# Who evicts the second half of a depthwise convolution: ScalarE, or VectorE with ScalarE's square behind it

**Trace summary.** One profiled execution on the slowest core, in us unless ns is written; L12 is line 12 of the kernel. 1 busy time (PEld: TensorE's weight loads), 2 busy tenths in 40 slices (PEclk: granted clock), 3 DMA queues, 4 the chain that ended last, 5 costly groups with the idle time before them and its releaser, 6 DMA issues.

```text
span 1473.7 us, 25459 instructions; the slowest of 8 cores (1466.9 to 1473.7 us)
## 1 busy us (share of the span) xinstructions
PE 1384.7 (94%) x9666; PEld 934.5 (63%) x9666; DVE 956.1 (65%) x1607; ACT 781.1 (53%) x1378; POOL 164.1 (11%) x284
## 2 busy tenths in 40 slices
PE   4999579999999999999899999999999999999996
PEld 2667346666666666666566666666666666666676
DVE  4555568687832587862378768758876237979656
ACT  1445565877720577850155345338786008676345
POOL 2000111111100111110001110111111001121100
PEclk9999899999999999999999999999999999999998
DMA  9464233744445344445424543534445454575423
GB/s 139 54 118 143 70 104 49 117 82 72 72 68 79 50 78 78 74 78 79 73 44 65 79 72 58 79 66 80 78 72 86 71 88 75 95 129 106 80 47 78
DMA packets 76964, 118.88 MB, mean 81 GB/s; under 512 B 5520, under 2 KB 40128, under 8 KB 76848
## 3 DMA queue, kind: packets, MB, share of 16 engines
q0 software_dynamic: 59696, 99.82, 42.7%
q1 hardware_dynamic: 17152, 17.44, 5.0%
HBM read 200.21 MB, written 8.39 MB: 142 GB/s over the span
## 4 chain that ended last, share of the span: by engine, by line
PE 72%; DVE 14%; ACT 5%; issue 4%; SPq 3%; DMA 2%; POOL 0%; DVEq 0%; ACTq 0%; POOLq 0%
PE ps L431 50%; PE ps L648 15%; DVE hr L1101 3%; SPq L1592 3%; PE ps L688 2%; DVE hr L1104 2%; DMA hb<-xT 2%; PE ps L554 1%; PE ps L494 1%; DVE arena L1325 1%; DVE cb L1336 1%; DVE cb L1398 1%; DVE arena L1391 1%; ACT cb L972 1%; DVE arena L1408 1%
## 5 line engine op out<-in xcount | busy, mean ns | idle before, releaser
L431 PE MATMUL ps<-hb,ringA 128*128 128x344 bf16 (+9 forms) x5952 | 878.7, 310 | 45.0 <-DMA hb<-xT 21.1
L431 PEld LDWEIGHTS ps<-hb,ringA 128*128 128x128 bf16 x5952 | 584.1, 98 | 334.7 <-issue 50.8
L781 ACT ACTIVATE hb<-hr,PT 128x344 bf16<-128x344 f32 (+6 forms) x144 | 96.4, 672 | 289.8 <-DVE hr L1104 289.7
L648 PE MATMUL ps<-arena,ringB 128*128 128x344 bf16 (+5 forms) x1584 | 231.5, 307 | 1.4 <-DVE hr L1349 0.9
L911 ACT ACTIVATE gb<-ps,PT 128x344 bf16<-128x344 f32 (+5 forms) x264 | 144.4, 547 | 165.9 <-PE ps L431 157.3
L648 PEld LDWEIGHTS ps<-arena,ringB 128*128 128x128 bf16 x1584 | 153.0, 97 | 78.9 <-issue 3.0
L1456 POOL DMA_DIRECT2D ringA<-wA x130 | 92.9, 715 | 756.2 <-PE ps L431 592.3
L1349 DVE SCALAR_TENSOR_TENSOR hr<-hr,DT,ps 128x344 f32<-128x344 f32 (+5 forms) x72 | 40.4, 568 | 152.1 <-PE ps L648 152.1
L1336 DVE SCALAR_TENSOR_TENSOR cb<-gb,PT,cb 128x1017 f32<-128x1017 bf16 (+3 forms) x60 | 77.1, 1285 | 75.3 <-ACT cb L914 75.3
L1325 DVE SCALAR_TENSOR_TENSOR arena<-ps,PT,cb 128x330 bf16<-128x330 f32 (+3 forms) x180 | 94.8, 568 | 47.4 <-PE ps L431 37.6
L914 ACT ACTIVATE cb<-ps,DT,PT 128x330 f32<-128x330 f32 (+3 forms) x180 | 114.0, 634 | 0.0
(11 more groups left out here) (141 smaller groups left out, 1244.3 us busy)
## 6 DMA issues: line engine op xcount, KB each, us to landing
ringA<-wA POOLq DMA_DIRECT2D x130, 512.0 KB, 6.5
ringB<-wB POOLq DMA_DIRECT2D x27, 704.0 KB, 8.1
hb<-xT POOLq DMA_DIRECT2D x6, 688.0 KB, 33.4
hr<-xT SPq DMA_DIRECT2D x2, 2064.0 KB, 8.8
hr<-xT POOLq DMA_DIRECT2D x3, 1376.0 KB, 15.5
outT<-hr SPq DMA_DIRECT2D x2, 1376.0 KB, 6.6
hb<-wB POOLq DMA_DIRECT2D x10, 256.0 KB, 9.0
hr<-hr SPq DMA_DIRECT2D x64, 32.2 KB, 2.9
```

The costliest lines, as they stand in the source:

```text
L431: mm = pe.matmul(ps[b][:, 0:n], lhs(k), rhs(k), start=(k == 0), stop=(k == nk - 1))
L648: mm = pe.matmul(ps[where[e]][:, 0:b - a], ringB[:, (B0[s, h] + oc) % RB, k, :], hid[:, k, a - lo:b - lo], start=(k == 0), stop=(k == NFC ...
L781: act.activation(out=hb[:, c, it.a:it.b], in_=it.src(c), func=AF.Identity, bias=pcol(bname, off + c), scale=pcol(gname, off + c)) \
```

**Timings so far.**

| what | before |
|---|---|
| median of 3 executions | 1475.77 us |
| the profiled execution, its time | 1475.26 us |
| its span on the slowest core | 1473.7 us |
| PE busy | 1384.7 us (94%) |
| VectorE (DVE) busy | 956.1 us (65%) |
| ScalarE (ACT) busy | 781.1 us (53%) |
| chain that ended last | PE 72%, DVE 14%, ACT 5%, issue 4%, SPq 3% |
| 135 to 165 us: busy of PE, DVE, ACT | 26.24, 16.74, 25.31 of 30.00 us |

**Task.**

```python
a = a_val * jax.nn.sigmoid(a_gate)
a = dwconv(a, conv_w, conv_b)                         # 31 taps
a = jax.nn.silu(layer_norm(a, n_g, n_b))              # (B, L, D_A)
...
return jnp.concatenate([a, p], axis=-1) @ w_out + b_out
```

**Modification.** In the second half VectorE adds the bias and writes the fp32 copy, and casts it; ScalarE's square waits for VectorE's eviction instead of the convolution. VectorE also waits for the bias table (`p4`) at its start.

```diff
         def conv_out(h, g):
             b = where["conv", h, g]
-            act.activation(out=ac32(h, g), in_=ps[b][:, 0:MH], func=AF.Identity, bias=P4[:, g:g + 1], scale=1.0) \
-                .wait_op(*at("conv", h, g), "sem-ge").then_inc(*done("a_ev", h, g))
+            if h == 0:
+                act.activation(out=ac32(h, g), in_=ps[b][:, 0:MH], func=AF.Identity, bias=P4[:, g:g + 1], scale=1.0) \
+                    .wait_op(*at("conv", h, g), "sem-ge").then_inc(*done("a_ev", h, g))
+            else:
+                act.wait_ge(*at("a_evict", g))
             if zring_free(h, g):
                 act.wait_ge(*at(*zring_free(h, g)))
             act.activation(out=zring[:, g % 4, 1, :], in_=ps[b][:, 0:MH], func=AF.Square, bias=P4[:, g:g + 1], scale=1.0) \
...
             dve.wait_ge(*at("wtab",))
+            dve.wait_ge(*at("p4",))
             dve.wait_ge(*at("ct",))
...
         def conv_unit(h, g):
+            if h == 1:
+                dve.tensor_scalar(out=ac32(1, g), in0=ps[where["conv", 1, g]][:, 0:MH], scalar1=P4[:, g:g + 1], scalar2=None, op0=ALU.add) \
+                    .wait_op(*at("conv", 1, g), "sem-ge").then_inc(*done("a_evict", g))
             if zring_free(h, g):
                 dve.wait_ge(*at(*zring_free(h, g)))
-            dve.tensor_copy(out=zring[:, g % 4, 0, :], in_=ac32(h, g)).wait_op(*at("a_ev", h, g), "sem-ge").then_inc(*done("a_zb", h, g))
+            dve.tensor_copy(out=zring[:, g % 4, 0, :], in_=ac32(h, g)) \
+                .wait_op(*(at("a_evict", g) if h else at("a_ev", 0, g)), "sem-ge").then_inc(*done("a_zb", h, g))
```

**Predicted.** VectorE was to replace ScalarE as pacesetter, delaying the SyncE stores that end the stage. Five units at 0.2 us plus 0.9 us for the norm's start gave 1475.8 + 1.9 = 1477.7 us, range 1474 to 1481.

**Effect.** New time over old: 1.0037, so close to no change.

The changed kernel took 1481.8 us (median of 7 executions) against 1475.77 us. Executions in which the cores of a die ran at a lower clock are in the medians and left out of the ratios: the ratio is 1.0037, 95% interval 1.0023 to 1.0051, or 5.5 us slower (3.4 to 7.5). The same kernel was timed a second time beside the experiments: 1479.14 us (11 executions) against 1476.15 us, ratio 1.0017 (1.0008 to 1.0026), or 2.5 us slower (1.2 to 3.8).

What follows compares the result with a forecast made beforehand.

Steps and rivals of the forecast that it cites:

- Who sets the pace: Second half of the convolution: VectorE's unit becomes 1.9 us, so it replaces ScalarE (1.71 us), 0.2 us a unit later.
- What ends the stage: SyncE's back-to-back stores, about 0.65 us each, start after the first half's eighth swish; VectorE's reordering copy waits for the last.
- How much later: Delay up to the first half's eighth swish: 1.0 us from units plus 0.9 us from the norm's start, 1.9 us.
- five units at 0.2 us: Units up to the first half's eighth swish, each 0.2 us longer with VectorE setting the pace: 1.0 us.
- the norm's start: First half's norm starts about 0.9 us later: VectorE's statistics stand behind evictions, ScalarE's square behind VectorE.
- That nothing takes the delay up: After the stage, no later work absorbs the 1.9 us, so the whole kernel ends that much later.
- The last eviction behind the reordering copy: End of the second half's evictions: it waits behind VectorE's copy, but its consumers have some 7 us to spare.
- the slower end that the prediction named: TensorE's fourth output group waits for the last square, restarts late at lower clock: some 6 us more, 1484 us.

**Why the prediction was right in its mechanism and too low in its size.**

**The main cause.** The change makes VectorE the engine that sets the pace while the first half's norm runs, and this puts off the eighth swish of that half, at whose end SyncE begins a row of stores; nothing behind that row gives the time back. From the convolution's first matmul to the first store it is 47.41 us in place of 44.75, 2.66 us more. Moving only the eight early evictions to VectorE brought the same 47.41 us and 2.1 us (0.4 to 3.5) of time; moving only the eight late ones left 44.74 us and a ratio of 0.9994 (0.9967 to 1.0021). Holding ScalarE up for 2.27 us ahead of the seventh swish, with no eviction moved, cost 2.2 us (0.9 to 3.5). Doing each of VectorE's evictions twice put the first store 5.81 us later and cost 5.2 us (3.4 to 7.1).

**Who sets the pace: right.** The prediction gave VectorE a unit of 1.9 us; it is 1.93 us without a gap, against ScalarE's 1.71 us before. The eviction took 0.48 us, and the cast began 0.51 us behind the eviction's start, as forecast.

**What ends the stage: right.** SyncE issues the first 32 stores one behind the other, from 156.80 us on, and the chain of waits of the changed kernel goes through them to the last landing (start us, us, what):

```profile
156.80 0.69 SPq L1600
...
163.30 0.60 SPq L1600
...
178.03 1.87 DMA ringB<-arena
```

That is (178.03 - 156.80) / 32 = 0.66 us for each issue on average, and 1.87 us for the landing of the last. The Trainium skill, page "DMA: Bandwidth & Descriptors", section "Issuing engines are not separate DMA queues", calls the time to initiate a DMA usually small beside the DMA itself. In this trace one issue, 0.66 us, is shorter than one landing, 1.87 us, but not small beside it. A landing (1.9 us is the median of all 64 stores in the profile) overlaps the issues behind it, so that the row costs 21.2 us of issues and one landing, and this is why the start of the row decides.

**How much later: the step that failed.** The prediction summed five units at 0.2 us and 0.9 us for the norm's start to 1.9 us. The first store came 2.66 us later, so the sum was 0.76 us too small. The kernel before, ScalarE's table load ahead of the norm and then VectorE's first five multiplies (L1157) and the fourth add (L1159), which feeds the seventh and eighth swish:

```profile
140.68 1.28 ACT L773 ACT_TABLE_LOAD   x1
...
143.54 0.69 DVE L1157 TENSOR_TENSOR hb<-hb,ps 128x516 f32<-128x516 f32 x1
...
144.35 0.69 DVE L1157 TENSOR_TENSOR hb<-hb,ps 128x516 f32<-128x516 f32 x1
...
145.75 0.69 DVE L1157 TENSOR_TENSOR hb<-hb,ps 128x516 f32<-128x516 f32 x1
...
148.15 0.68 DVE L1157 TENSOR_TENSOR hb<-hb,ps 128x516 f32<-128x516 f32 x1
...
149.85 0.68 DVE L1157 TENSOR_TENSOR hb<-hb,ps 128x516 f32<-128x516 f32 x1
150.46 0.68 DVE L1159 TENSOR_TENSOR hb<-hb,ps 128x516 f32<-128x516 f32 x1
```

Counted from the convolution's first matmul, this and the timeline of the changed kernel give the delay in three steps:

| point | before | after | later by |
|---|---|---|---|
| the norm's first multiply | 143.54 - 108.01 = 35.53 | 146.32 - 109.40 = 36.92 | 1.39 |
| its fourth add | 150.46 - 108.01 = 42.45 | 154.03 - 109.40 = 44.63 | 2.18 |
| the first store | 152.75 - 108.01 = 44.74 | 156.80 - 109.40 = 47.40 | 2.66 |

The units between first multiply and fourth add gave 0.79 us, less than the forecast 1.0. That this is close is in part luck. The forecast compared steady units, 1.9 with 1.71 us, but before the change the four steps between these multiplies took 0.81, 1.40, 2.40 and 1.70 us, so that ScalarE's pace of 1.71 held only in the last; with it they took 1.33 us and then 1.93 each. The norm's start was undersized, 1.39 for 0.9: the chain of waits of the changed kernel runs through each of the first three evictions (L1255), with the squares (L850) and the first of the norm's steps between them.

```profile
139.77 0.50 DVE hb L1255
140.36 0.05 issue
140.41 0.48 ACT arena L850
...
141.88 0.49 DVE hb L1255
142.46 0.05 issue
142.51 0.48 ACT arena L850
143.00 1.28 ACT L773
144.29 0.52 ACT st L773
144.84 0.40 ACT ps L775
145.29 0.30 issue
145.60 0.49 DVE hb L1255
146.15 0.17 issue
146.32 0.68 DVE hb L1160
...
147.65 0.68 DVE hb L1160
```

The first two put ScalarE's table load at 143.00 where the kernel before has it at 140.68: 0.93 us later, counted from the first matmul. This is the part that the prediction gave a reason for, and it had it right. The third eviction, ahead of the first multiply, adds the other 0.46 us, which the prediction left out of the norm's start. The last 0.48 us, between fourth add and first store, the prediction put at nothing: the seventh and eighth swish stand behind the square of that unit, and this square now waits for an eviction that VectorE begins only at the end of the fourth add (154.64 us). ScalarE had time to spare (0.21 us idle ahead of this square, 0.75 ahead of the next), but its order put the wait ahead of the work that counts.

**That nothing takes the delay up: right.** From first to last matmul of the program the kernels take 2.5 us more with the early evictions moved, 2.8 to 3.8 us with the change in its two profiles, 2.4 us with ScalarE held up, and 5.8 us with the evictions doubled, for first stores that come 2.66, 2.66, 2.26 and 5.81 us later. The last eviction behind the reordering copy cost nothing, as forecast: with only the late evictions moved, TensorE's wait for it (4.82 us) is followed by one of 7.51 us for the copy, and from first to last matmul it takes 1351.4 us as before. So the slower end that the prediction named, TensorE restarting late at a lower clock for some 6 us more, did not come. TensorE's first matmul behind the copy starts 2.79 and 2.75 us later in the two profiles of the change, and the one just before it, which waits for the last square, 4.77 us in both: the copy takes in that longer wait. The granted clock from 165 to 230 us, where both levels (2.4 and 1.2 GHz) occur, was 0.86 of full speed before and 0.86 and 0.85 with the change (means of the eight cores).

**The time itself.** The forecast was 1477.7 us, at most 1481; the first comparison gave 1481.8, the second, of the same kernel, 1479.14 us, 2.5 us over the kernel before. The undersized delay alone would have stayed in the range, 1475.8 + 2.7 = 1478.5 us. What carried the first comparison out of it is the other 2.8 of its 5.5 us, for which the prediction had no term: it put the scatter of the program's two ends and of the slowest core at nothing. In the profile of the first comparison the slowest core lost time at the end, where the change does nothing. ScalarE's last normalisation there, in the changed kernel, whose span is 1481.8 us:

```profile
1466.63 3.88 ACT L786 ACTIVATE hr<-hr,PT 128x147 f32<-128x147 f32 x8 [1.15 <-DVE hr L1107]
```

and in the kernel before, whose span is 1473.7 us:

```profile
1464.16 3.88 ACT L786 ACTIVATE hr<-hr,PT 128x147 f32<-128x147 f32 x8 [1.15 <-DVE hr L1104]
```

From its end the output stores took 1481.8 - 1470.51 = 11.3 us in the one and 1473.7 - 1468.04 = 5.7 us in the other. The start of the convolution lay at 108.7 us against 107.5 (means of eight cores), but over all the profiles it lies between 107.1 and 109.0 us, at 108.7 in one whose evictions are those of before. For the changed kernel's other executions the spans of the cores were recorded. The mean of the eight cores was 1475.9 us in the first comparison and 1474.9 in the second (means over the executions in the ratios), and the slowest core lay 3.9 us above it in the one and 2.5 in the other: 1.4 of these 2.4 us came from a slowest core that stood farther behind. Of the kernel before, the spans were recorded only for the profiled execution of the first comparison, so that why those executions were longer stays open; the second comparison did not show it again.

**What to carry to other kernels.**

An engine that is busy 56% of a stretch is not free there: ask what its units would be with the new work in them, and compare that with the unit of the engine that is relieved, 1.93 against 1.71 us here. Then look at what the relieved engine has next in its own order: a wait for the new owner, placed ahead of the step that starts the next stage, passes the delay on even where that engine has time to spare. When a change is worth a few microseconds in a thousand, read it from a point that all traces share (here the first convolution matmul), where the delay shows to 0.1 us, and give the time of the whole kernel a range as wide as its loads and stores scatter.

**What the runs showed of the hardware that was not expected.**

A row of small stores was paced by their issue and not by the transfers: each of SyncE's stores took 0.66 us to issue, 32 in a row 21.2 us, while the last landed in 1.87 us. And a delay of the stage went through 1,300 us of later work almost unchanged: 5.81 us at the first store with the evictions doubled were 5.8 us at the last matmul.
